# Token projections: another order of the column chunks, staged stores in two parts, page fetches behind the stores, the indexer key read in PSUM

### What does this kernel compute?

```python
h = _rms_norm(x, mix_norm)
q, k, v, qi, ki, wi, hq, hf, hi, hg, ga, gr = _split_cols(h @ w_in)
q = _rope(_rms_norm(q.reshape(b, t, N_HEADS, HEAD_DIM), q_norm), pos)
k = _rope(_rms_norm(k.reshape(b, t, KV_HEADS, HEAD_DIM), k_norm), pos)
qi = _rope(qi.reshape(b, t, IDX_HEADS, IDX_DIM), pos)
ki = _rope(ki.reshape(b, t, 1, IDX_DIM), pos)[:, :, 0]
wi = wi * (IDX_HEADS ** -0.5)
att = attend(q, k, v, qi, ki, wi)
rec, S = _hgrn2_branch(hq, hf, hi, hg, lb, s0, hg_norm)
```

### Which lines change?

The chunks get another order: the wide indexer chunk ("qk") becomes chunk 1 and so alternates with the first two query chunks, indexer queries alternate with the second query chunk and the key, and the two value chunks come last. Places of the weights and the steps at which they are loaded and split are set anew; the low part of chunk 1 is computed behind the first norm and ahead of the rotary tables. A staged chunk is stored in two parts, tiles 0 to 5 and the rest. The turned indexer key gets a staging tile of its own and is stored tile by tile. Page fetches start at step 20 instead of 9 and stand behind the stores of their step. The indexer key and weights are no longer copied out of PSUM by ScalarE: VectorE reads them there, and the PSUM slot is released by VectorE. A wide step is finished on VectorE behind the statistics of the next step, not at once, and is turned four steps later instead of three.

```diff
-CHUNKS = [("q", 0, 0), ("hv", 2632, 0), ("q", 256, 2), ("hv", 2888, CW), ("k", 512, 0), ("qi", 1024, 0), ("qk", 1280, 2)]
+CHUNKS = [("q", 0, 0), ("qk", 1280, 2), ("q", 256, 2), ("qi", 1024, 0), ("k", 512, 0), ("hv", 2632, 0), ("hv", 2888, CW)]
+PLACE = (2, 0, 3, 2, 0, 3, 1)
+HAD = {3: 0, 4: 1, 5: 2, 6: 1}
...
-LOAD_AT = {2: 2, 6: 3, 12: 4, 16: 5, 28: 6}
-SPLIT_AT = {0: 1, 6: 2, 11: 3, 18: 4, 24: 5, 41: 6}
-LOW_AT = {2: 1, 8: 2, 13: 3, 20: 4, 26: 5, 43: 6}
+LOAD_AT = {1: 2, 3: 3, 11: 4, 18: 5, 26: 6}
+SPLIT_AT = {0: 1, 7: 2, 14: 3, 22: 4, 32: 5, 42: 6}
+LOW_AT = {9: 2, 16: 3, 24: 4, 34: 5, 44: 6}
...
+    FIRST = 6
+    FETCH_AT = 20
...
+        ki_stage = s.sb("ki_stage", [P, P])
...
         def turn_later(m):
-            return m + (3 if kind(m) == "qk" else 4)
+            return m + 4
...
             def load(c):
-                if c > 2:
-                    sp.wait_ge(w_lo_done, c - 2)
+                if c > 1:
+                    sp.wait_ge(w_lo_done, max(c - 2, 1))
...
             def store_stage(m):
...
-                sp.dma_start(dst[b:b + 2].rearrange("b p t -> p b t"), stage[:, at, :, :]).then_inc(stage_stored[at], 16)
-                if kind(m) == "qk":
-                    sp.dma_start(kiT_d[0:1].rearrange("b p t -> p b t"), stage[:, 1 - at, 0:1, :]
-                                 ).then_inc(stage_stored[1 - at], 16)
+                cols, sem = (slice(0, FIRST * P), stage_stored) if STEPS[m][1] < TT - 1 else (slice(FIRST * P, T), rest_stored)
+                sp.dma_start(dst[b:b + 2].rearrange("b p t -> p b t")[:, :, cols], stage[:, at, :, cols]).then_inc(sem[at], 16)
+
+            def store_ki(m):
+                n = STEPS[m][1]
+                sp.wait_ge(kept_done, turns_through(m))
+                to = slice(n * P, (n + 1) * P) if n < TILES else slice(SEQ, T)
+                sp.dma_start(kiT_d[0][:, to], ki_stage[:, 0:to.stop - to.start]).then_inc(ki_stage_stored, 16)
...
             for m in range(M):
                 c, n = STEPS[m]
-                if m == TT:
+                if m == FETCH_AT:
                     sp.wait_ge(table_in, 16)
-                if TT <= m < TT + DB * PAGES // 2:
-                    fetch(2 * (m - TT))
-                    fetch(2 * (m - TT) + 1)
-                if m in LOAD_AT:
-                    load(LOAD_AT[m])
-                if m >= KEEP_LATER and STEPS[m - KEEP_LATER][1] == TT - 1 and turns(m - KEEP_LATER):
+                if m >= KEEP_LATER and STEPS[m - KEEP_LATER][1] in (FIRST - 1, TT - 1) and turns(m - KEEP_LATER):
                     store_stage(m - KEEP_LATER)
+                if m >= KEEP_LATER and kind(m - KEEP_LATER) == "qk":
+                    store_ki(m - KEEP_LATER)
...
-            store_stage(M - 1)
+                if m in LOAD_AT:
+                    load(LOAD_AT[m])
+                if FETCH_AT <= m < FETCH_AT + DB * PAGES // 2:
+                    fetch(2 * (m - FETCH_AT))
+                    fetch(2 * (m - FETCH_AT) + 1)
...
                 if m >= 4:
                     pe.wait_ge(take_done, m - 3)
+                    if kind(m - 4) == "qk":
+                        pe.wait_ge(out_done, turns_through(m - 4))
...
                 if kind(m) == "qk":
-                    last = nc.scalar.activation(stage[:, 1 - at % 2, 0, to], turned[:, x, 2, cols], ACT.Copy)
+                    if n:
+                        act.wait_ge(ki_stage_stored, 16 * n)
+                    last = nc.scalar.activation(ki_stage[:, 0:cols.stop - cols.start], turned[:, x, 2, cols], ACT.Copy)
...
-                    if kind(m) == "qk":
-                        nc.scalar.activation(ki_in[:, m % 4, :], proj[:, m % 4, CW:QK], ACT.Copy)
...
-                    done(rope(ki_in[:, slot, 0:HD].rearrange("p (h d) -> p h d", d=HD), n, 1, cs, sn, o))
-                    nc.vector.tensor_scalar(ki_out[:, n % 2, 2 * HD:2 * HD + HEADS], ki_in[:, slot, HD:KI_COLS],
+                    done(rope(proj[:, slot, CW:CW + HD].rearrange("p (h d) -> p h d", d=HD), n, 1, cs, sn, o))
+                    nc.vector.tensor_scalar(ki_out[:, n % 2, 2 * HD:2 * HD + HEADS], proj[:, slot, CW + HD:QK],
                                             float(HEADS) ** -0.5, None, ALU.mult).then_inc(out_done, 1)
...
                 if normed(m):
                     norm(m)
                     if m == 0:
+                        low(1)
                         tables_with(0)
...
                 waiting = m
-                if kind(m) == "qk":
-                    finish(m)
-                    waiting = None
```

More of the change, by code:

```diff
@@ L980, in token_projections @@
         wlo = (hand.wlo, s.sb("wlo", [P, KD, CW], F32R))
-        sq_room = s.sb("sq", [P, 4 * KI_COLS])
-        ki_in = sq_room[:, :].rearrange("p (a b) -> p a b", b=KI_COLS)
-        sq = sq_room[:, 0:CW]
+        sq = s.sb("sq", [P, CW])[:, :]
         ki_out = s.sb("ki_out", [P, 2, 2 * HD + HEADS])
+        ki_stage = s.sb("ki_stage", [P, P])
         taken = s.sb("taken", [P, 4, CW])
@@ L1003, in token_projections @@
         ki_stored = [s.sem(f"ki_stored{n}") for n in range(2)]
+        ki_stage_stored = s.sem("ki_stage_stored")
         proj_done, take_done, sq_done = s.sem("proj_done"), s.sem("take_done"), s.sem("sq_done")
@@ L1009, in token_projections @@
         stage_stored = [s.sem(f"stage_stored{n}") for n in range(2)]
+        rest_stored = [s.sem(f"rest_stored{n}") for n in range(2)]
         block = s.block()
@@ L1028, in weights @@
                 return wide.rearrange("p (k c) -> p k c", c=QK)
-            place = (c + 2) % WS
+            place = PLACE[c]
             if place == WS - 1:
@@ L1064, in load @@
                 if kind_of(c) == "qk":
-                    sp.wait_ge(w_lo_done, c - 1)
                     sp.dma_start(raw[(c + 1) % 2][:, :, 0:KI_COLS], wv[:, :, at + CW:at + QK]).then_inc(w_loaded[(c + 1) % 2], 16)
@@ L1121, in _ @@
                 sp.wait_ge(ki_stored[slot], 32 * ((TT + 1 - slot) // 2))
+            sp.wait_ge(ki_stage_stored, 16 * TT)
             for slot in range(2):
-                sp.wait_ge(stage_stored[slot], 16 * 3)
+                sp.wait_ge(stage_stored[slot], 16 * (3 - slot))
+                sp.wait_ge(rest_stored[slot], 16 * (3 - slot))
         @block.gpsimd
@@ L1167, in hi @@
                 to = weights(whi, c)
-                act.wait_ge(w_loaded[c % 2], 16 * ((c + 1) // 2))
+                act.wait_ge(w_loaded[c % 2], 16 * (c // 2 + 1))
                 if kind_of(c) == "qk":
-                    act.wait_ge(w_loaded[(c + 1) % 2], 16 * (c // 2 + 1))
-                    act.wait_ge(proj_done, max(STEPS.index((x, TT - 1)) for x in (c - 3, c - 4)) + 1)
+                    act.wait_ge(w_loaded[(c + 1) % 2], 16)
                     nc.scalar.activation(to[:, :, CW:QK], raw[(c + 1) % 2][:, :, 0:KI_COLS], ACT.Copy)
-                elif c >= WS:
-                    act.wait_ge(proj_done, STEPS.index((c - WS, TT - 1)) + 1)
+                elif c in HAD:
+                    act.wait_ge(proj_done, STEPS.index((HAD[c], TT - 1)) + 1)
                 nc.scalar.activation(to[:, :, 0:CW], raw[c % 2], ACT.Copy).then_inc(w_hi_done, 1)
@@ L1183, in keep @@
                     act.wait_ge(stage_stored[at % 2], 16 * (at // 2))
-                if n == 0 and kind(m) == "qk":
-                    act.wait_ge(stage_stored[1 - at % 2], 16 * 2)
+                if n == FIRST and at >= 2:
+                    act.wait_ge(rest_stored[at % 2], 16 * (at // 2))
                 x = count(turns, m) % 2
@@ L1309, in finish @@
                     if n >= 2:
-                        dve.wait_ge(turn_done, turns_through(m - 2))
+                        dve.wait_ge(turn_done, turns_through(m - 4))
                         dve.wait_ge(ki_stored[n % 2], 32 * (n // 2))
                     o = ki_out[:, n % 2, 0:2 * HD].rearrange("p (h d) -> p h d", d=HD)
-                    done(rope(ki_in[:, slot, 0:HD].rearrange("p (h d) -> p h d", d=HD), n, 1, cs, sn, o))
-                    nc.vector.tensor_scalar(ki_out[:, n % 2, 2 * HD:2 * HD + HEADS], ki_in[:, slot, HD:KI_COLS],
+                    done(rope(proj[:, slot, CW:CW + HD].rearrange("p (h d) -> p h d", d=HD), n, 1, cs, sn, o))
+                    nc.vector.tensor_scalar(ki_out[:, n % 2, 2 * HD:2 * HD + HEADS], proj[:, slot, CW + HD:QK],
                                             float(HEADS) ** -0.5, None, ALU.mult).then_inc(out_done, 1)
@@ L1321, in _ @@
                 if not turns(m):
+                    if waiting is not None and not any(turns(x) for x in range(m, M)):
+                        finish(waiting)
+                        waiting = None
                     continue
```

### What does the profiler show before the change?

One profiled execution on the slowest core, in us unless ns is written; L12 is line 12 of the kernel. 1 busy time (PEld: TensorE's weight loads), 2 busy tenths in 40 slices (PEclk: granted clock), 3 DMA queues, 4 the chain that ended last, 5 costly groups with the idle time before them and its releaser, 6 DMA issues. The chain is left out here.

```text
span 2894.7 us, 49785 instructions
## 1 busy us (share of the span) xinstructions
PE 2793.8 (97%) x19107; PEld 2699.3 (93%) x19107; DVE 1399.2 (48%) x2996; ACT 706.8 (24%) x1378; POOL 572.8 (20%) x384
## 2 busy tenths in 40 slices
PE   8999999999989988999989989989999999999998
PEld 7999999999979976999967879979999999999998
DVE  6223333333456637999914668756363333322223
ACT  5111111111333326122213555420231111111111
POOL 0112222111210012211232222221212211222120
PEclk9999999999999999999999999999999999999999
DMA  4111111111133130343354153244211111111101
GB/s 134 44 44 43 44 53 55 51 43 36 37 125 106 60 88 22 97 134 116 118 142 133 43 171 102 62 138 133 56 37 54 56 51 43 43 43 48 53 22 61
DMA packets 239558, 213.02 MB, mean 74 GB/s; under 512 B 27106, under 2 KB 216834, under 8 KB 239298
## 3 DMA queue, kind: packets, MB, share of 16 engines
q1 hardware_dynamic: 229122, 180.85, 21.0%
q10 hardware_dynamic: 6336, 18.88, 1.7%
q0 software_dynamic: 3968, 11.54, 1.5%
HBM read 168.00 MB, written 43.21 MB: 73 GB/s over the span
## 5 line engine op out<-in xcount | busy, mean ns | idle before, releaser
L639 DVE TENSOR_TENSOR ff_prod<-ff_silu,ff_gu 128x384 f32<-128x384 f32 x132 | 68.7, 521 | 795.9 <-ACT ff_silu L424 795.5
L97 PE MATMUL ff_gu<-front_hhi,over_whi 128*128 128x384 f32 (+1 forms) x1056 | 339.9, 322 | 1.0 <-DVE front_hlo L583 0.7
L97 PE MATMUL ff_gu<-rear_hhi,rear_branches 128*128 128x384 f32 (+1 forms) x1056 | 338.6, 321 | 1.2 <-DVE rear_hlo L623 1.2
L99 PE MATMUL ff_gu<-front_hhi,over_wlo 128*128 128x384 f32 (+1 forms) x1056 | 338.7, 321 | 0.0
L98 PE MATMUL ff_gu<-front_hlo,over_whi 128*128 128x384 f32 (+1 forms) x1056 | 338.6, 321 | 0.0
L98 PE MATMUL ff_gu<-rear_hlo,rear_branches 128*128 128x384 f32 (+1 forms) x1056 | 338.5, 321 | 0.0
L99 PE MATMUL ff_gu<-rear_hhi,rear_branches 128*128 128x384 f32 (+1 forms) x1056 | 338.5, 321 | 0.0
L424 ACT ACTIVATE ff_silu<-ff_gu 128x384 f32<-128x384 f32 x132 | 61.3, 465 | 859.4 <-PE ff_gu L99 859.4
L325 POOL TENSOR_TENSOR over_wlo<-over_hand,over_whi 128x1024 fp32r<-128x1024 f32 x62 | 149.1, 2427 | 580.2 <-ACT over_whi L419 579.9
L325 POOL TENSOR_TENSOR rear_branches<-ff_raw,rear_branches 128x1024 fp32r<-128x1024 f32 x62 | 149.7, 2433 | 571.0 <-ACT rear_branches L419 571.0
L97 PE MATMUL sel_proj<-front_hhi,proj_sel_whi 128*128 128x384 f32 (+1 forms) x672 | 215.5, 321 | 0.5 <-PEq L69 0.5
(11 more groups left out here) (418 smaller groups left out, 6559.1 us busy)
## 6 DMA issues: line engine op xcount, KB each, us to landing
scratch_feat<-sel_stage ACTq DMA_DIRECT2D x32, 528.0 KB, 2.7
proj_sel_raw<-in_w_in SPq DMA_DIRECT2D x28, 512.0 KB, 3.7
over_hand<-in_ffn_w_gate SPq DMA_DIRECT2D x22, 512.0 KB, 3.8
over_hand<-in_ffn_w_up SPq DMA_DIRECT2D x22, 512.0 KB, 3.7
over_hand<-in_ffn_w_down SPq DMA_DIRECT2D x22, 512.0 KB, 3.7
ff_raw<-in_ffn_w_down SPq DMA_DIRECT2D x22, 512.0 KB, 3.3
ff_raw<-in_ffn_w_gate SPq DMA_DIRECT2D x20, 512.0 KB, 3.9
ff_raw<-in_ffn_w_up SPq DMA_DIRECT2D x20, 512.0 KB, 3.9
```

Source lines behind the costliest of these rows:

```text
L97: nc.tensor.matmul(out, w_hi, x_hi, start=first, stop=False)
L99: return nc.tensor.matmul(out, w_lo, x_hi, start=False, stop=last)
L639: nc.vector.tensor_tensor(prod[:, 0:w], act_out[:, b, 0:w], gu[:, b, 1, 0:w], ALU.mult).then_inc(prod_done, 1)
```

### How long did it take before?

| what | value |
|---|---|
| time, median of 3 runs (lowest to highest) | 2891.18 us (2888.78 to 2892.44) |
| the profiled execution's own time | 2896.38 us |
| its span in the trace | 2894.7 us |
| TensorE (PE) busy, share of the span | 2793.8 us, 97% |
| VectorE (DVE) busy | 1399.2 us, 48% |
| ScalarE (ACT) busy | 706.8 us, 24% |
| first and last projection matmul of the stage start at | 834.1 us and 1044.3 us |

### What did the forecast say?

TensorE was taken to carry the stage's time, so only its idle time could be won: 5.6 + 2.5 + 4.6 + 8 + 1 - 2.5 = 19.2 us less, giving 2872 us, range 2864 to 2882.

### What happened to the run time?

The edit hardly moved the run time (-0.25%).

| | before | after |
|---|---|---|
| time, median of 20 runs | 2893.63 us | 2887.38 us |
| ratio to before, 95% interval | | 0.9975 (0.9963 to 0.9987) |
| span of the profiled execution | 2894.7 us | 2891.0 us |
| stage: first projection matmul to the next stage's first issue | 834.10 to 1055.86 us, 221.8 | 834.10 to 1048.05 us, 214.0 |
| first to last projection matmul | 834.1 to 1044.3 us | 834.1 to 1045.3 us |

The kernel became 0.25% faster, some 7 us (6.3 by the two medians), where 19 were forecast. Of the 7.8 us that the stage lost, its tail gave 8.8 and its body, from the first to the last projection, took 1.0 back: what the change removed there came back in another form.

What follows compares the result with a forecast made beforehand.

Steps and rivals of the forecast that it cites:

- The wait for the second chunk's low part, 5.6 us: Start of the stage: TensorE's 5.6 us wait goes, since VectorE computes the low part ahead of the rotary tables.
- the clock behind it, 2.5 us: Behind the low part's wait: granted clock 0.83 over 20 us, about 3 us lost, 2.5 counted as gain.
- The 4.6 us of the last chunk's own phase: Last chunk: TensorE's idle 4.6 of 37 us, from staging that waits for a store, ends.
- The tail, 8 us: Stage end: 11 us from last projection to next stage become 3 us, as a small value store ends it; 8 less.
- The 1 us credited to the next stage's page turns: Next stage's first page turns: a shorter pause should keep the clock up, 1 us gained.
- VectorE's load: Interleaved pair of steps: VectorE needs 5.5 us against about 6.9 on TensorE, so it fits except at the start.
- New waits, 2.5 us: Start of the stage: VectorE is behind by the rotary tables; 2.5 us of new waits allowed as a loss.
- a risk of 2.2 us in each of nine pairs: VectorE's longer chain, PSUM key reads and single staging tile return 20 us; time stays 2892 us; within 0.2%: 0.06.
- The wait at the start: Start of the stage: VectorE, behind by the tables, makes TensorE wait; 2.5 us allowed.
- The rival account: Wide phase, from the follow-ups: VectorE, 16.5 of 20 us busy, is the limit; removed waits return as waits for VectorE.

### Why was the forecast wrong: the new waits were priced at 2.5 us and cost 11.6?

The forecast was 2872 us (2864 to 2882); measured were 2887.38 us, a ratio of 0.9975 (0.9963 to 0.9987) to the 2893.63 us of the kernel before. The direction held, the size did not. The main cause: three new waits of TensorE inside the stage, with the lower granted clock behind two of them, cost 11.6 us and gave back nearly all the idle time that the change removed there; the gain that stayed is the shorter tail. With two staging tiles for the indexer key and ScalarE's copy of the turned tile moved ahead of the square, and nothing else touched, the stage, from its first projection matmul to the next stage's first issue, shrank from 221.8 to 204.05 us instead of 214.0, and the time fell to 0.9936 (0.9914 to 0.9959) of it.

- **The wait for the second chunk's low part, 5.6 us, and the clock behind it, 2.5 us.** Right in kind: in the changed kernel no wait for that low part is listed, and the clock stays at 1.00 there. But the second chunk began only 4.2 us sooner, 13.1 us behind the stage's first matmul instead of 17.3. The low part is only just in time: the granted clock was 0.78 at the entry of the stage, which cost TensorE 1.3 us on its way to the chunk. Where it kept its full clock at the entry and so came to the chunk sooner, in the two runs with the weight load moved and with the early copy alone, it waited 1.5 and 1.6 us for the low part, and the chunk began at 13.2 and 13.4 us.
- **The 4.6 us of the last chunk's own phase.** Right that they go: from 1010 to 1030 us TensorE is busy for 20.00 us. The reason given, staging that waits for a store, holds for 3.2 of them; the other 1.4 us were two waits for a staging copy that stood behind other work in ScalarE's order. Both kinds of wait came back in the new order, the first by the single key tile.
- **The tail, 8 us.** Right, slightly more: 11.5 us from the last projection to the next stage became 2.7 us, since only a small value store ends the stage. The 1 us credited to the next stage's page turns was 0.5 us (101.0 us from its first issue to the next projections became 100.5), though its clock still fell: 0.66 in 1048 to 1052 us.
- **VectorE's load.** Right: 5.5 us were forecast for a pair of a query step and a wide step; 16.53 us in 20, with 153 instructions of TensorE at 53 a pair, make 5.7, and TensorE was busy throughout 870 to 910 us. (The forecast divided 16.76 us by nine steps; the window's 219 matmuls are about eight steps of 27, and 2.1 us a step in place of 1.9 gives the 5.7.)
- **New waits, 2.5 us: the step that failed.** They were allowed for VectorE's lag at the start alone. Three waits came, each for a copy by ScalarE, 7.1 us in all (2.25 + 3.65 + 1.2), and the lowered clock costs another 4.5 us, each 4 us window's busy time times the missing share of its clock: 1.7 behind the first wait and 2.8 behind the second. That is 11.6 us. With the 1.3 us at the entry 12.9 us came back, against the 12.7 (5.6 + 2.5 + 4.6) that went. Four turns of tiles that came behind the last projection before now stand ahead of it; they fit the rest of the 1.0 us by which the body grew.
- **What was not priced by itself: the single key tile.** It was named, with two other causes, as a risk of 2.2 us in each of nine pairs. It made TensorE wait once. ScalarE may not copy the next turned key until the previous 64 KB store has landed; that took 7.2 us from its issue, because the list of SyncE had a 1 MB weight load ahead of it, and the issue itself came 3.8 us behind the copy. TensorE waited 3.65 us and then ran at half clock. With a second tile the stage was 6.5 us shorter; with one tile and the load issued six steps later it was 6.8 us shorter, in a single trace whose clock also stayed full at the entry and behind the first wait. Either end of the wait removes it: TensorE was then idle for 0 and 0.14 us of 910 to 930 us, at full clock. The Trainium skill, "DMA: Bandwidth & Descriptors", section "Queues, rings and completion order", says that a transfer's semaphore increment lands only after every earlier write of the same DMA engine; the two runs fit this, 7.2 us behind the load and at most 3.6 us without it. They do not show that it is this order: by an estimate from the trace, the 1 MB and 768 KB ahead take 6 us at the 307 GB/s of 916 to 920 us.
- **The wait at the start.** It was put down to VectorE alone. In the trace ScalarE's copy of the first turned tile stands behind a square root that waits for VectorE's statistics of a later step. With the copy first the wait fell from 2.25 to 1.1 us, and the rest is a wait for VectorE's rotation; the third wait, 1.2 us, of the same kind, went altogether. Done alone, that edit shortened the stage by only 0.9 us, because the wait for the late key store grew from 3.65 to 6.1 us.

The rival account, that VectorE limits the phase in which the wide chunk takes part, is ruled out but for the start: with two key tiles and the early copy TensorE is busy for all of 870 to 970 us, with VectorE at 13.3 to 17.5 us in each 20. At the start VectorE still costs 1.1 us there, and 1.5 to 1.6 us for the low part where the clock stays full at the entry.

What the runs leave open: why the later stages vary by up to 16 us from one trace to the next with the same code (1414.1 to 1429.9 us), and why the clock fell behind some pauses and not behind others.

### What carries over to other kernels?

A single staging buffer makes an engine wait for a store's landing, and the landing depends on what stands ahead of the store in the issuing list: look there for bulk loads, and either give the buffer a twin or move the load. When a forecast removes idle time from a saturated engine, walk each new buffer's cycle (who fills it, who frees it, behind which wait and which transfer), and price the clock behind every new pause as well. Of two waits in a row, removing the earlier one alone only lengthens the later one: 0.9 us alone (one trace), 3.4 us once the other was gone.

### What did the runs show of the hardware that was not expected?

The clock fell behind short pauses in some traces and not in others. The 2.5 us pause at the stage's entry, with the same work ahead of it, was followed by a granted clock of 0.78 in 832 to 836 us in the changed kernel and of 1.00 in the kernel before (first row before, second after):

```profile
832.00:836.00 4.00, 1.90 (x16) 1.93 (x17) 0.00 (x0) 0.02 (x1) 0.00 (x0) 1.00 0.19 34
832.00:836.00 4.00, 1.90 (x9) 1.93 (x10) 0.00 (x0) 0.01 (x1) 0.00 (x0) 0.78 0.18 34
```

Over the six traces it was 1.00 three times and 0.74 to 0.86 three times. Behind the wait at 858 us it was 0.69 in 860 to 864 us in the changed kernel, after 2.25 us without matmuls; with the weight load moved, 2.73 us at the same place left it at 1.00:

```profile
850.00:870.00 20.00, 17.27 (x133) 16.99 (x132) 18.42 (x74) 6.71 (x18) 0.00 (x0) 1.00 0.21 67
```

The Trainium skill, "TensorE: Matmul & The Clock Gate", section "What's actually happening", says that one kernel shows different numbers of slow matmuls at its start from run to run. These traces, of different kernels and at a stage's entry, show the like. Nor did the price grow with the pause: 0 to 1.7 us behind 2.25 to 2.73 us, nothing behind 3.21 us in the kernel before (1.00 in 1032 to 1036 us), 2.8 us behind 3.65, 2.6 behind 5.6 in the kernel before, and 1.7 behind 6.1 with the early copy alone. A pause's price in clock is thus a range.
